# First four input-projection tiles on raw rows, their norm applied afterwards, in a one-core decoder layer

## The edit

The first two weight pairs (tiles 0 to 3, `u`) multiply x times the gain, without the norm, as soon as each row of x has been split in high and low parts; the second of these pairs has its split weights in a place of its own. The sums of squares go through TensorE in three pieces, the first two ahead of the last k-step of pair 0 and the third behind pair 0. The products of tiles 0 to 3 are copied out raw, multiplied by the reciprocal root on the vector engine (`scale_u`) and stored from there. While pair 1 runs, the normalised operand is written over the raw one, k-step by k-step, each when pair 1 has used it; tiles 4 and up read it. The small constants are loaded by the scalar engine's queue, the weights of pair 0 behind two rows of x. The work on S5 constants follows `scale_u(1)` on the vector engine, and the scalar engine's part of it follows the last row of the normalised operand. The ticks of the side steps are as before.

```diff
@@ -103,8 +103,9 @@
 QUADS, ROUNDS = NB // 4, HP * NB // 4
 S_TICK, S_STEP = 28 * NT, 6
 S_STEPS = {0: ["scores"], 1: ["exp", "k_load"], 2: ["p_turn"], 4: ["values"], 5: ["o_turn", "v_load"]}
-SIDE = {SIDE0 * NT + _n: [_step] for _n, _step in enumerate(S5_STEPS) if _step}
-SIDE[23 * NT] = [("qk_load", 0)]
+S5_TICK = SIDE0 * NT + 0
+SIDE = {S5_TICK + _n: [_step] for _n, _step in enumerate(S5_STEPS) if _step}
+SIDE[69] = [("qk_load", 0)]
...
                  weight_slot(0, "ow4"), weight_slot(8192, "ow5"), weight_slot(16384, "ow6"), weight_slot(AREA // 2, "ow7")]
+        ps = ctx.enter_context(nc.psum_tensor("ps", [P, 8, 512], F32))
         up_w = out_w[0:2]
+        early_w = [(at("B", 2 * n * KD * P * 4, f"early{n}_hi", [P, KD, P], F32R),
+                    at("B", (2 * n + 1) * KD * P * 4, f"early{n}_lo", [P, KD, P], F32R)) for n in range(2)]
...
+        def w_of(i, b):
+
+            return early_w[b] if i == 1 else (w_hi[:, b], w_lo[:, b])
+
+        IN_PIECES = [slice(0, 512), slice(512, 1024), slice(1024, N)]
+        in_ps = [ps_in[:, 0:x.stop - x.start] for ps_in, x in zip((ps[:, 6], ps[:, 7], ps[:, 6]), IN_PIECES)]
...
+            def u_store(i):
+                for b in range(2):
+                    sy.wait_ge(n_in.added, KD + 2 * i + b + 1)
+                    for g in range(P // GC):
+                        sy.dma_start(by_group(u_rows)[:, :, P // GC * (2 * i + b) + g],
+                                     stage[g * GC:(g + 1) * GC, b, 0:T].rearrange("p (t n) -> p t n", t=L)).then_inc(stored[b], 16)
+                    sy.dma_start(u_new[(2 * i + b) * P:(2 * i + b + 1) * P], stage[:, b, T:N]).then_inc(stored[b], 16)
+
             for k in range(KD):
+                if k == 2:
+                    weights(0)
                 sy.dma_start(acc[:, k], t["x"][:, k]).then_inc(x_in[k], 16)
-            sy.dma_start(ident[:], t["ident"]).then_inc(const_in, 16)
-            sy.dma_start(ones[:], t["ones"]).then_inc(const_in, 16)
-            sy.dma_start(gains[:], t["gains"]).then_inc(const_in, 16)
-            sy.dma_start(glu_b[:], t["glu_b"]).then_inc(const_in, 16)
-            sy.dma_start(lam[:], t["lam"]).then_inc(const_in, 16)
-            weights(0)
-
+            weights(1)
+            weights(2)
+            u_store(0)
+
+            sy.wait_ge(n_in.lo, KD)
             sy.wait_ge(n_in.h, KD)
             sy.dma_start(s5_in[:], t["s5_par"]).then_inc(s5_par_in, 16)
             sy.dma_start(bc_in[:], t["s5_bc"]).then_inc(s5_par_in, 16)
             sy.dma_start(s5_d[:], t["s5_d"]).then_inc(s5_par_in, 16)
-            weight_pairs(1, 5)
+            weights(3)
+            u_store(1)
+            weights(4)
...
+            for i in range(2):
+                for b in range(2):
+                    low_of(i, b)
             for b in range(2):
-                low_of(0, b)
-            with pool.Fori(1, P_GLU + 1) as i:
+                pool.wait_ge(mm_ready[b], 1)
+                low_of(2, b)
+            with pool.Fori(3, P_GLU + 1) as i:
...
-            squares(n_in, acc, lambda k: act.wait_ge(x_in[k], 16))
+                hi = (w_of(i, b) if isinstance(i, int) else w_of(0, b))[0]
+                s.activation(hi[:].rearrange("p k m -> p (k m)"), w_raw[:, b], ACT.Copy).then_inc(w_half, 1)
+
+            for dst, name in ((gains, "gains"), (ones, "ones"), (ident, "ident"), (glu_b, "glu_b"), (lam, "lam")):
+                act.dma_start(dst[:], t[name]).then_inc(const_in, 16)
+            for k in range(KD):
+                act.wait_ge(x_in[k], 16)
+                wait(act, n_in.added, k - 1)
+                s.activation(t_in.sq[:, k % 2], acc[:, k], ACT.Square).then_inc(n_in.sq, 1)
+                if k == 0:
+                    act.wait_ge(const_in, 80)
+                s.activation(op_hi[:, k], acc[:, k], ACT.Copy, scale=gains[:, 0, k:k + 1]).then_inc(n_in.hi, 1)
+                if k == 1:
+                    for b in range(2):
+                        weight_high(0, b)
             for b in range(2):
-                weight_high(0, b)
-            root(n_in)
-            high_parts(n_in)
-
-            act.wait_ge(lam_a, 1)
-            s.activation(sp[:, 1], sp[:, 0], ACT.Exp, scale=-1.0).then_inc(lam_e, 1)
-
-            act.wait_ge(s5_par_in, 48)
-            s.activation(s5_t[:, 0], s5_in[:, 2], ACT.Tanh, scale=1.0 / 16).then_inc(a5, 1)
-            act.wait_ge(d5p, 1)
-            s.activation(s5_t[:, 4], s5_t[:, 2], ACT.Tanh, scale=0.5).then_inc(a5, 1)
-            s.activation(s5_t[:, 5], s5_t[:, 3], ACT.Sin).then_inc(a5, 1)
-            s.activation(s5_t[:, 6], s5_t[:, 3], ACT.Sin, scale=0.5).then_inc(a5, 1)
-
+                weight_high(1, b)
+            for n, x in enumerate(IN_PIECES):
+                act.wait_ge(n_in.sum, n + 1)
+                s.activation(t_in.rs[:, x], in_ps[n], ACT.Sqrt, bias=EPS, scale=1.0 / D).then_inc(n_in.rs, 1)
...
-            for i in range(T_U // 2):
+            def u_raw(i):
...
-                    weight_high(i + 1, b)
-                    act.wait_ge(mm_free[b], i + 1)
-                    for g in range(P // GC):
-                        act.dma_start(by_group(u_rows)[:, :, P // GC * (2 * i + b) + g],
-                                      stage[g * GC:(g + 1) * GC, b, 0:T].rearrange("p (t n) -> p t n", t=L)).then_inc(stored[b], 16)
-                    act.dma_start(u_new[(2 * i + b) * P:(2 * i + b + 1) * P], stage[:, b, T:N]).then_inc(stored[b], 16)
+
+            def normed_high(k):
+                act.wait_ge(n_in.h, k + 1)
+                if k < KD - 1:
+                    act.wait_ge(n_in.sum, len(IN_PIECES) + k + 1)
+                else:
+                    act.wait_ge(mm_ready[1], 2)
+                s.activation(op_hi[:, k], t_in.tmp[:, k % 2], ACT.Copy).then_inc(n_in.hi, 1)
+
+            u_raw(0)
+            for b in range(2):
+                weight_high(2, b)
+            for k in range(KD - 2):
+                normed_high(k)
+            u_raw(1)
+            for k in range(KD - 2, KD):
+                normed_high(k)
+
+            act.wait_ge(lam_a, 1)
...
-            add_squares(n_in)
             dve.wait_ge(const_in, 80)
-            inverse_root(n_in)
-            normed_parts(n_in, acc, 0)
+            for k in range(KD):
+                add_square(n_in, k)
+                dve.wait_ge(n_in.hi, k + 1)
+                v.scalar_tensor_tensor(out=op_lo[:, k], in0=acc[:, k], scalar=gains[:, 0, k:k + 1], in1=op_hi[:, k].bitcast(F32),
+                                       op0=ALU.mult, op1=ALU.subtract).then_inc(n_in.lo, 1)
+            for n, x in enumerate(IN_PIECES):
+                dve.wait_ge(n_in.rs, n + 1)
+                step(v.reciprocal(t_in.rstd[:, x], t_in.rs[:, x]))
+
+            def scale_u(i):
+                for b in range(2):
+                    dve.wait_ge(mm_free[b], i + 1)
+                    rows = stage[:, b, 0:T].rearrange("p (t k) -> p t k", t=L)
+                    v.tensor_tensor(rows, rows, t_in.rstd[:, 0:T].rearrange("p (k t) -> p t k", t=L), ALU.mult)
+                    new = stage[:, b, T:N].rearrange("p (t b) -> p t b", t=TS)
+                    v.tensor_tensor(new, new, t_in.rstd[:, T:N].rearrange("p (b t) -> p t b", t=TS), ALU.mult).then_inc(n_in.added, 1)
+
+            scale_u(0)
+            for k in range(KD + 1):
+                if k < KD:
+                    wait(dve, n_in.lo, KD + k - 1 if k > 1 else 0)
+                    v.scalar_tensor_tensor(out=t_in.tmp[:, k % 2], in0=acc[:, k], scalar=gains[:, 0, k:k + 1],
+                                           in1=t_in.rstd[:], op0=ALU.mult, op1=ALU.mult).then_inc(n_in.h, 1)
+                if k:
+                    dve.wait_ge(n_in.hi, KD + k)
+                    v.tensor_tensor(op_lo[:, k - 1], t_in.tmp[:, (k - 1) % 2], op_hi[:, k - 1].bitcast(F32),
+                                    ALU.subtract).then_inc(n_in.lo, 1)
+            scale_u(1)
...
+            def product_pair(i, ready, done):
+
+                for b in range(2):
+                    te.wait_ge(w_split[b], i + 1)
+                    wait(te, mm_free[b], i)
...
+                        w_h, w_l = w_of(i, b)
+                        for part, (w, x) in enumerate(((w_h, op_hi), (w_h, op_lo), (w_l, op_hi))):
...
+                    if done and k < KD - 1:
+                        mm.then_inc(n_in.sum, 1)
+
+            def in_total(n):
+                x = IN_PIECES[n]
+                pe.matmul(in_ps[n], ones[:], t_in.sum[:, x], start=True, stop=True).then_inc(n_in.sum, 1)
+
+            def first_ready(k):
+                te.wait_ge(n_in.lo, k + 1)
+                if k == KD - 1:
+                    te.wait_ge(n_in.added, KD)
+                    for n in range(2):
+                        in_total(n)
 
             te.wait_ge(const_in, 80)
-            sum_squares(n_in, 0)
-            product_pair([(0, b, b, 0) for b in range(2)], range(KD), op_hi, op_lo, lambda k: te.wait_ge(n_in.lo, k + 1), 0)
```

(54 more changed lines are left out.)

## The program it belongs to

```python
def decoder_layer(x, conv_state, lru_state, ssm_re, ssm_im, k_past, v_past, lp):
    h = rms_norm(x, lp['norm_pre_mix'])
    proj = h @ lp['w_in']
    xa, u, q, k, v, gates = jnp.split(proj, SPLITS, axis=-1)
    ya, new_conv, new_lru = rglru_branch(xa, ...)
    yb, new_re, new_im = s5_branch(u, ssm_re, ssm_im, ...)
    yc = dilated_window_attention(q, k, v, k_past, v_past)
    g = jax.nn.sigmoid(gates)                       # three gates of 1024 columns
    merged = g[0] * (ya @ w_proj_a) + g[1] * (yb @ w_proj_b) + g[2] * (yc @ w_proj_c)
    x = x + rms_norm(merged @ w_out, norm_post_mix)
    h2 = rms_norm(x, norm_pre_mlp)
    ff = jnp.square(jax.nn.relu(h2 @ mlp_w1)) @ mlp_w2
    return x + rms_norm(ff, norm_post_mlp), ...
```

## The kernel as it stood

| | before |
|---|---|
| time, median of 3 runs (lowest, highest) | 2019.51 us (2018.59, 2022.03) |
| the profiled execution: its time, span | 2019.91 us, 2018.1 us |
| TensorE matmuls (PE) busy | 1929.6 us (96%) |
| vector engine (DVE) busy | 1202.1 us (60%) |
| scalar engine (ACT) busy | 725.9 us (36%) |
| GpSimd (POOL) busy | 696.7 us (35%) |
| chain that ended last, by engine | PE 85%, DVE 7%, issue 2%, ACT 2%, DMA 2% |

### Its profile

The page is one execution under the profiler, slowest core; times in us unless marked ns, Lnnn a source line. Parts: engine busy times, 40 slices in busy tenths (PEclk is TensorE's granted clock), DMA queues, the critical chain, the costliest instruction groups (busy, mean ns, idle before and its releaser), DMA issues.

```text
span 2018.1 us, 34437 instructions
## 1 busy us (share of the span) xinstructions
PE 1929.6 (96%) x14516; PEld 1828.0 (91%) x14516; DVE 1202.1 (60%) x1422; ACT 725.9 (36%) x958; POOL 696.7 (35%) x346
## 2 busy tenths in 40 slices
PE   4999999999999998999899999899999999999996
PEld 3899899998898897777899999899999999999996
DVE  7894541154444543666345582786564566869998
ACT  4211221144434334766311023432443445433332
POOL 1122011111111112444346661113876672523414
PEclk9999999999999999999999999999999999999998
DMA  3433334646767642330245333352244357566333
GB/s 125 101 100 109 92 112 135 214 146 217 233 186 232 218 160 90 102 100 22 96 157 185 126 106 99 107 189 96 88 172 154 121 202 267 168 205 204 128 130 129
DMA packets 185310, 293.88 MB, mean 146 GB/s; under 512 B 36912, under 2 KB 128304, under 8 KB 181584
## 3 DMA queue, kind: packets, MB, share of 16 engines
q1 hardware_dynamic: 173072, 263.71, 40.7%
q10 hardware_dynamic: 12096, 28.12, 3.8%
HBM read 212.76 MB, written 76.92 MB: 144 GB/s over the span
## 4 chain that ended last, share of the span: by engine, by line
PE 85%; DVE 7%; issue 2%; ACT 2%; DMA 2%; POOL 1%; SPq 0%; DVEq 0%; POOLq 0%; ACTq 0%
PE ps L2458 40%; PE ps L2871 24%; PE ps L2754 3%; PE ps L2654 3%; PE ps L2681 2%; PE ps L2693 2%; PE ps L2597 1%; PE ps L2478 1%; PE ps L2778 1%; PE ps L2559 1%; PE ps L2578 1%; DVE xq L2240 1%; PE ps L2811 1%; PE ps L2546 1%; PE ps L2586 1%
## 5 line engine op out<-in xcount | busy, mean ns | idle before, releaser
L1075 POOL TENSOR_TENSOR w_lo<-w_raw,w_hi 128x1024 fp32r<-128x1024 f32 x54 | 133.3, 2468 | 653.2 <-ACT w_hi L1234 653.2
L2458 PE MATMUL ps<-op_hi,w_hi 128*128 128x352 f32 x1536 | 345.5, 333 | 9.8 <-POOL w_lo L1075 5.0
L2458 PE MATMUL ps<-op_lo,w_hi 128*128 128x352 f32 x1536 | 334.4, 326 | 0.0
L2458 PE MATMUL ps<-op_hi,w_lo 128*128 128x352 f32 x1536 | 332.5, 324 | 0.0
L2458 PEld LDWEIGHTS ps<-op_hi,w_hi 128*128 128x128 f32 x1536 | 260.5, 189 | 21.1 <-issue 14.2
L2458 PEld LDWEIGHTS ps<-op_lo,w_hi 128*128 128x128 f32 x1536 | 263.6, 189 | 0.0
L2458 PEld LDWEIGHTS ps<-op_hi,w_lo 128*128 128x128 f32 x1536 | 262.5, 189 | 0.0
L1284 ACT ACTIVATE stage<-ps 128x1056 f32<-128x1056 f32 x48 | 50.5, 1053 | 306.5 <-PE ps L2458 306.5
L1083 POOL TENSOR_TENSOR w_hi<-w_raw,zeros 128x1024 fp32r<-128x1024 f32 x26 | 64.8, 2491 | 172.7 <-DMA w_raw<-in_w 69.9
L2871 PE MATMUL ps<-do_hi,w_hi 128*128 128x264 f32 x560 | 114.0, 285 | 1.5 <-DVE w_lo L2296 1.0
L2871 PE MATMUL ps<-do_lo,w_hi 128*128 128x264 f32 x560 | 113.2, 284 | 0.0
(11 more groups left out here) (431 smaller groups left out, 4505.7 us busy)
## 6 DMA issues: line engine op xcount, KB each, us to landing
w_raw<-in_w SPq DMA_DIRECT2D x101, 512.0 KB, 4.2
t_raw<-tmp_h SPq DMA_DIRECT2D x28, 1056.0 KB, 5.8
kc<-in_k_cache SPq DMA_DIRECT2D x48, 448.0 KB, 5.1
vc<-in_v_cache SPq DMA_DIRECT2D x48, 448.0 KB, 6.6
out_keep<-stage ACTq DMA_DIRECT2D x24, 528.0 KB, 2.7
tmp_gate_d<-stage ACTq DMA_DIRECT2D x24, 528.0 KB, 4.1
gate_t<-tmp_gate_d SPq DMA_DIRECT2D x24, 528.0 KB, 3.7
tmp_h<-o_t SPq DMA_DIRECT2D x18, 528.0 KB, 3.1
```

Source lines behind the costliest of these rows:

```text
L1075: pool.tensor_tensor(w_lo[:, b].rearrange("p k m -> p (k m)"), w_raw[:, b], w_hi[:, b].rearrange("p k m -> p (k m)").bitcast(F32), ALU.sub ...
L2458: mm = pe.matmul(ps[:, 3 * dst + q, 0:BLK], w[:, b, w0 + n], x[:, k, q * BLK:(q + 1) * BLK], start=(n == 0 and part == 0), stop=(n == len( ...
```

## On the chip

Slower: a run takes 0.59% more time than it did.

The changed kernel takes 2032.49 us (median of 4 runs, 2030.00 to 2032.95) against 2019.05 us before (4 runs): slower by 13.4 us by the medians. Over all runs the ratio is put at 1.0059, with a 95% interval of 1.0046 to 1.0072. The profiled execution took 2032.45 us, its span is 2030.6 us, 12.5 us over that of before.

A forecast was written before the change was run, and what follows sets the result against it. TensorE bounds this stretch, but the vector engine's late kpad sets the end: taps wait until 203.5 us, 13 us later than before, plus about 2 us for the restart, giving 2034 us, range 2025 to 2042.

The forecast's parts named there:

- The path that was named: Vector engine after pair 1: 72.5 + 4.3 copies + 2.2 high parts + 1.3 low part + 2.8 scaling, about 83; kpad about 203.5.
- The way out that was priced at 2012 us: In-place rows keep closer to raw ones, S5 work begins about 65 us, wait ends near old taps; faster given 0.07.
- TensorE's start: Pair 0's first product at about 15 us instead of 32.25, once two rows of x and the split weights are in.
- The lead at tile 4: Tile 4 starts at about 75 us instead of about 87.5, so TensorE is 12 to 13 us ahead.
- The start of the S5 work: Vector engine, behind scale_u: about 83 us instead of 48.40, 35 us later.
- The length of the S5 work: Vector engine, start of S5 work to kpad: 48.40 to about 168.4 before, shifted to about 83 to 203.5.
- The split of the wait: TensorE stands first briefly at the turn, then at the taps until 203.5, 13 us later than before.
- The clock term: TensorE's restart after such a gap costs about 2 us, as at 62.33 us in the kernel before.
- All behind moves along: Everything after the taps is tied to TensorE's order and shifts by the same delay.

## Review

### Why the prediction was right, and which terms were mis-sized

The main cause: the vector engine makes the constants of the S5 branch (kpad is the last), for which two of TensorE's side steps, the turn and then the taps, wait. The change puts its work on the normalised operand and on the raw products of tiles 2 and 3 ahead of these constants, and the end of that work waits for TensorE's second weight pair (pair 1). So kpad ends at 203.70 instead of 168.33 us, while the S5 steps keep their place in TensorE's order. TensorE, 9.3 us ahead at tile 4, stood 9.4 us at the turn and 11.4 us at the taps. With the constants made late alone, in the kernel before and with nothing of the early start, the time was 2032.23 us; the changed kernel's is 2032.49.

- **Direction and size.** Forecast were 2034 us and slower, with 2025 to 2042 as range; measured 2032.49. The path that was named (copies, high parts, low part, scaling, S5 constants, kpad, taps) is the one that the trace shows. The way out that was priced at 2012 us needed the S5 work to begin at about 65 us; it began at 87.94. That the time fell within 2 us of the forecast is partly luck: some of the terms below missed by 3 to 7 us, and these errors cancelled or didn't count.
- **TensorE's start was mis-sized**: about 15 us was said, 22.23 measured. The small constants are loaded beside x; the last of them, 3 KB issued at 3.08 us, landed at 11.51, and the kernel makes no high part before all of them are in. Then the two splits of pair 0's weights on GpSimd took 6.15 us, with the vector engine at work beside them, against 4.66 before.
- **The lead at tile 4 was mis-sized with it**: 12 to 13 us was said, 9.3 measured (78.41 us; 87.77 before). The start alone would have cost 7 us of it. But the prediction's terms up to the end of pair 1, 15 + 25 + 4.5 + 25, give 69.5 us, or some 71 with the totals, where it went on with 72.5; the pieces themselves held (26.7, 4.0 and 24.7 us measured). The shorter lead didn't matter, since it ended in the wait.
- **The start of the S5 work was mis-sized**: 83 us was said, 87.94 measured, 39.5 us later than before instead of 35. Pair 1 ended at 77.6 us instead of 72.5, with TensorE's start, and the scaling of the two raw tiles took 4.4 us instead of 2.8; the copies, high parts and low part between them took 5.9 us instead of 7.8.
- **The length of the S5 work was mis-sized the other way, and covered the step above.** It was carried over unchanged at 119.9 us (48.40 to 168.33). It took 115.8 us (87.94 to 203.70), so kpad came at 203.70, where 203.5 was forecast: two errors of 4 to 5 us that cancelled by luck. The reason is below, among the points on the hardware.
- **The split of the wait was wrong, without effect.** TensorE was to stand briefly at the turn and then at the taps; it stood 9.4 us at the turn and 11.4 at the taps. Only when kpad ends sets the end.
- **The clock term held.** About 2 us was said for the restart at the lower clock; from taps to states the trace shows 2.2 us more than before, with a granted clock of 0.50 in the first 5 us.
- **"All behind moves along" held until the attention and then not quite.** The delay was 15.6 us there and 12.5 at the end of the profiled execution (13.4 by the timed runs). Some two microseconds come back in the output product, where a wait for GpSimd's split weights went from 3.1 to 0.4 us. Whether the change did that isn't settled: in the kernel before with the constants made late alone, at the same total time, that wait was 2.8 us, and in the changed kernel with only SyncE's wait and the two loads behind it moved, at 2032.83 us, it was 3.0.
- **What the prediction didn't see**: SyncE's own wait for the constants, ahead of the weights of tile 15. It cost nothing in the changed kernel. With the side steps six ticks later it held TensorE 10.6 us at the taps, and the time was 2022.86 us; with the loads behind it moved as well, 2016.40, against 2019.82 for the kernel before beside it.

The rival, that the early start costs by itself, is out: that last kernel has the whole early start and is faster than before. It is a gain of 3.4 us by the medians. In its profiled execution TensorE was 8 us ahead at tile 4; a wait of 3.2 us at the taps and 2.3 us of lower clock behind it left 2.3 us at the attention. A place of the steps without any wait was not tried.

### What to carry to other kernels

When an engine's work is moved to let TensorE start sooner, follow what that engine made next and find where in TensorE's fixed order it is used: here 22 us of slack were eaten by a delay of 35, and TensorE's lead only made the wait longer. A step that is placed by position in the program has to move with its inputs, and so has every other engine's wait for the same inputs: taking the first wait away brought up the second, in SyncE's order, at once. A control that delays the one suspected input in the old kernel settles such a question in a single run.

### What the runs showed of the hardware

A weight split on GpSimd, beside the vector engine's chain of S5 constants, holds that chain up for most of its own length. In the changed kernel a vector operation on 128x16 that otherwise takes 0.17 us took 2.40, beside a split (timelines of the vector engine and of GpSimd):

```profile
98.11 0.60 DVE L1707 TENSOR_TENSOR s_t<-s_t 128x16 f32<-128x16 f32 x3
98.74 2.40 DVE L1710 TENSOR_SCALAR s_t<-s_t 128x16 f32<-128x16 f32 x1
...
98.71 2.40 POOL L1096 TENSOR_TENSOR w_lo<-w_raw,w_hi 128x1024 fp32r<-128x1024 f32 x1 [35.88 <-ACT w_hi L1242]
```

The Trainium skill says in "SBUF — State Buffer", section "SBUF: two separate sides", that the two engines share a pair of ports as an exclusive lock: of a GpSimd operation and a vector operation that needs the pair (one in a mode with two ports, or with two inputs in SBUF against a GpSimd operation that reads there), the one that starts first has it for its whole length and the other blocks fully. The trace agrees: 2.40 us, the length of the split, which began 0.03 us ahead.

The number of splits gives the length of the S5 work in each kernel. It took 119.9 us before, with ten splits in it (59.93 to 163.6 us); 115.8 us in the changed kernel, with eight, since TensorE, standing still, frees no weight buffer and no split runs from 176.6 us until kpad is done; 117.8 us, with nine, in the changed kernel with the steps two ticks later (89.01 to 206.84) and again with six (88.00 to 205.79); and 119.9 us, with ten, with six ticks and the loads moved (89.19 to 209.11). That is 2.1 us a split. So here a TensorE that keeps running makes its own constants later: without the two splits more than in the changed kernel, kpad would by this sum have ended at 205.0 us, ahead of the 206.1 at which TensorE came to the taps, and the remaining wait of 3.2 us would be gone. No run tried that.
